# Key products in f32 on two column groups of the array, halves added at the turn

## Chip, cores and metric

One Trainium2 chip, a program on all 8 cores. The metric is the device time in microseconds of the slowest core; less is better. Three runs of the kernel before gave 1117.36, 1130.12 and 1142.9 us; their median, 1130.12 us, is its time.

## The reference, cut

One layer of a decoder, for 512 prompt rows and 8 sample rows. The change acts on the scores of the cross attention.

```python
D_MODEL = 2048; N_MEM = 256; XA_HEADS = 4; XA_HEAD_DIM = 512; D_FF = 4 * D_MODEL
u = RMSNorm(h) @ w_in                         # then four mixers, each 512 wide
h = h + mix @ w_out
# cross attention over 256 memory rows, mn = rmsnorm(mem)
k = mn @ w_k;  v = mn @ w_v
q = rmsnorm(h) @ w_q
s = einsum('bthd,bmhd->bhtm', q, k) * XA_HEAD_DIM ** -0.5
h = h + (softmax(s) @ v) @ w_o
h = h + relu(rmsnorm(h) @ w_up) ** 2 @ w_down
```

All inputs are f32.

## The kernel before

Each core owns 64 prompt rows and one sample row (65 rows, `R`), and streams all weights through a ring of eight slots of 1 MB; a unit is one such slot, four contracted tiles of 128 by 512 columns. Products with weights are made from two rounded parts: ScalarE rounds half a unit (`hi_tail`), VectorE or GpSimd subtracts it from the weights (`ring_l`), and TensorE multiplies three times for each tile, high by high, high by low and low by high. The scores of the prompt are computed as (q times the transpose of w_k) times the memory, so that for each head the 64 rows of q are multiplied with four key units. Each key unit gives one bank of 64 by 512, which ScalarE copies to `nat`, TensorE turns by four transposes and VectorE copies into `qk_t`. The order on TensorE is: the query units, the sixteen key units with the turn of unit i - 1 behind unit i, the sample scores behind unit 1, the two score products behind units 12 and 15, the products of memory and probabilities, and then the value, output, up and down units. A slot is loaded again once TensorE has used it.

Of the kernel before, what the change touches and what calls it, by code (L numbers as in the profile page):

```python
# [27 lines left out]
P = 128  # L28
# [46 lines left out]
def u_k(i):  # L75
    return U_K + i + 2 * (i >= 2)
# [19 lines left out]
OTHERS = {U_CK: "cache_kt", U_CK + 1: "cache_kt", U_MN: "mem_n", U_MN + 1: "mem_n", u_cv(0): "cache_v", u_cv(1): "cache_v",  # L96
          **{u_kv(q): "w_mem" for q in range(KG)}}

ROUNDED = [n for n in range(U_OUT, N_UNIT) if n not in OTHERS]
SLOTS_IN, SLOTS = 4, 8  # L100
SLOT = [n % SLOTS_IN if n < U_OUT else (n - U_OUT) % SLOTS for n in range(N_UNIT)]
TURN = [SLOT[:n].count(SLOT[n]) for n in range(N_UNIT)]
# [24 lines left out]
def lows(g):  # L127
# [7 lines left out]
PI_IN = 3.1415925  # L135


K_ID, K_ONE, K_TRI, K_SH, K_PM, K_SEL, K_ON64, K_U, K_TAU, K_VAL = np.cumsum(
    [0, P, P, R, 4 * R, 4 * R, P, P, W, TAU]).tolist()
N_CST = K_VAL + NT + 1  # L140

ROWS_SMALL = 24

# [1 line left out]
def constants(core):  # L145

    c = np.zeros((P, N_CST), np.float32)
    p = np.arange(P)
    c[:, K_ID:K_ID + P] = np.eye(P)
    c[:, K_ONE:K_ONE + P] = 1.0  # L150
    c[:OWN, K_TRI:K_TRI + OWN] = np.arange(OWN)[:, None] <= np.arange(OWN)[None, :]
    for d in range(4):
        for r in range(OWN):
            c[r - d if r >= d else OB + r - d, K_SH + R * d + r] = 1.0
        c[OWN if d == 0 else OB + 3 - d, K_SH + R * d + OWN] = 1.0
    for g, w in enumerate(POOL_W):
        for r in range(OWN):
            cnt = np.float32(1.0) / np.float32(min(w, OWN * core + r + 1))
            for d in range(w):
                c[r - d if r >= d else OB + r - d, K_PM + R * g + r] += cnt  # L160
            c[r, K_PM + R * g + r] -= 1.0
        c[OWN, K_PM + R * g + OWN] = np.float32(1.0 / w) - 1.0
        for d in range(1, w):
            c[OB + HIST - d, K_PM + R * g + OWN] += np.float32(1.0 / w)
    c[OWN, K_SEL:K_SEL + P] = 1.0
    c[:OWN, K_ON64:K_ON64 + P] = 1.0
    c[:W, K_U:K_U + W] = p[:W, None] < p[None, :W]
    c[:, K_TAU:K_TAU + TAU] = np.arange(TAU)
    for i in range(NT):
        c[:W, K_VAL + i] = OWN * core - (SEQ - OWN) + W * i + (W - 1 - p[:W]) >= 0  # L170
    c[:R, K_VAL + NT] = 1.0
    return c


# [17 lines left out]
def build(nc, io, outs):  # L192
# [10 lines left out]
    def at(name, shape, off, dt=F32):  # L203
        return nc.alloc_sbuf_tensor_at(name, shape, dt, offset=off)

    def new(name, shape, dt=F32):
        n = 4
        for x in shape[1:]:
            n *= x
        return at(name, shape, take(n), dt)  # L210

    with ctx:
# [113 lines left out]

        ta_h, ta_l, tb_h = (at(x, [P, KT, R], A_PO + 4160 * i, F32R) for i, x in enumerate(("ta_h", "ta_l", "tb_h")))
        tb_l = at("tb_l", [P, KT, R], A_XO, F32R)
        tg = new("tg", [P, 4, R])
        t_bf = new("t_bf", [P, KT])  # L330
        s5v = new("s5v", [P, 2, NST, NT])
# [154 lines left out]

        idn = cst[:, K_ID:K_ID + P]
        ones = cst[:, K_ONE:K_ONE + P]
        tri = cst[:, K_TRI:K_TRI + R]
        tau = cst[:, K_TAU:K_TAU + TAU]  # L490

# [3 lines left out]
        def arrived(n):  # L495

            return slot_in[SLOT[n]], 16 * (TURN[n] + 1)
# [9 lines left out]

        def tail_end(n):

            return 2 * ROUNDED.index(n) + 1  # L510

        def low_done(g):

# [177 lines left out]
        def _(act):  # L691
# [174 lines left out]
            def hi_to(g):  # L866

                for i in range(here_at[0], min(g + 1, N_TAIL)):
                    sl, w, _ = half(ROUNDED[i // 2], i % 2)
                    act.wait_ge(*arrived(ROUNDED[i // 2]))  # L870
                    if i >= HB_TAIL:
                        act.wait_ge(s.used, 2 * ROUNDED[(i - HB_TAIL) // 2] + (i - HB_TAIL) % 2 + 1)
                    go(hi_tail[i % HB_TAIL][:], ring[sl][:, w], ACT.Copy, s.w_hi)
                here_at[0] = max(here_at[0], g + 1)
# [25 lines left out]

            def nat_out(m, last, rows, scale=None):

                hi_to(tail_end(last) + 5)
                act.wait_ge(s.used, 2 * last + 2)
                if m >= 2:
                    act.wait_ge(s.nat_t, m - 1)
                kw = {} if scale is None else {"scale": scale}
                go(nat[0:rows, m % 2, :], ps[0:rows, HB[m % 4], :], ACT.Copy, s.nat_rdy, **kw)
# [3 lines left out]
            for n in range(4):  # L912
                nat_out(n, U_Q + 4 * n + 3, R, rh[:, 1:2])
            for i in range(16):
                nat_out(4 + i, u_k(i), OWN)
                if i == 4:
                    act.wait_ge(s.ss_ask, 1)
                    go(p_s[:], p_s[:], ACT.Exp, s.ss_exp)
                if i >= 14:
                    j = i - 14  # L920
                    if j:
                        hi_to(tail_end(U_MN - 1) + 4)
                    act.wait_ge(s.p_ask, j + 1)
                    go(pr[:, j, :], pr[:, j, :], ACT.Exp, s.p_exp, bias=smx[:, 2 * j:2 * j + 1],
                       accum_out=smx[:, 2 * j + 1:2 * j + 2])
# [22 lines left out]
        def _(pe):  # L948
# [221 lines left out]
            def unit(n, bank, xs, rows, first, last):  # L1170

                for hh in range(2):
                    g = tail_end(n) - 1 + hh
                    pe.wait_ge(*low_done(g))
                    for kk in (2 * hh, 2 * hh + 1):
                        w = slice(512 * (kk % 2), 512 * (kk % 2) + 512)
                        i = three(ps[0:rows, bank, :], xs[kk][0], xs[kk][1], hi_tail[g % HB_TAIL][:, w],
                                  ring_l[SLOT[n]][:, 512 * kk:512 * kk + 512], first and kk == 0, last and kk == 3)
                    i.then_inc(s.used, 1)

            def pairs(t_hi, t_lo, k0):
                return [(t_hi[:, k, :], t_lo[:, k, :]) for k in range(k0, k0 + 4)]
# [19 lines left out]
            def turn_nat(m, rows):  # L1202

                pe.wait_ge(s.nat_rdy, m + 1)
                if m >= 2:
                    pe.wait_ge(s.nat_ev, m - 1)
                for j in range(4):
                    i = pe.transpose(ps[:, TB[m % 2], rows * j:rows * j + rows], nat[0:rows, m % 2, P * j:P * j + P], idn[0:rows, 0:rows])  # L1208
                i.then_inc(s.nat_t, 1)

            def units(bank, u0, t_hi, t_lo, ready, count=KG):

                for q in range(count):
                    pe.wait_ge(*ready(q))
                    unit(u0 + q, bank, pairs(t_hi, t_lo, 4 * q), R, q == 0, q == count - 1)
# [55 lines left out]
            for i in range(16):  # L1271
                hd, m = i // 4, 4 + i
                pe.wait_ge(s.nat_rdy, m - 3)
                pe.wait_ge(s.nat_ev, hd + 1)
                unit(u_k(i), HB[m % 4], pairs(tb_h, tb_l, 4 * hd), R, True, True)
                if i:
                    turn_nat(m - 1, OWN)
                if i == 1:
                    sample_scores()
                if i == 10:  # L1280
                    sample_columns()
                if i == 12:
                    scores(0)
            turn_nat(19, OWN)
            scores(1)
            for j in range(2):
                pe.wait_ge(s.p_rdy, j + 1)
# [73 lines left out]
        def _(v):  # L1361
# [380 lines left out]
            def query(n):  # L1742
                v.wait_ge(s.nat_t, n + 1)
                w = slice(4 * n, 4 * n + 4)
                cp(t_bf[:, w], turned(TB[n % 2], R)[:, :, OWN])
                nat_turned(n, tb_h[:, w, :], tb_l[:, w, :])

            for n in range(4):
                lo_to(tail_end(U_Q + 4 * n + 3) + 3)
                if n:  # L1750
                    query(n - 1)
                else:
                    v.wait_ge(s.mt_in, 16)
                w = slice(4 * n, 4 * n + 4)
                tt(mem_t[:, w, :], mem_t[:, w, :], wide(gains[:, 3, w], NMEM), ALU.mult, s.mg_rdy)
# [29 lines left out]
                stt(x, x, smx[:, 2 * j + 1:2 * j + 2], rm_row[:], ALU.mult, ALU.mult, s.p_rdy)  # L1785

            for i in range(16):
                lo_to(tail_end(u_k(i)) + 3)
                if i:
                    keys(i - 1)  # L1790
                if i == 1:
                    sample_softmax()
                if i == 7:
                    v.wait_ge(s.ss_exp, 1)
                    step(v.tensor_reduce(smx[0:1, 8:12], p_s[:], AX.X, ALU.add))
                    step(v.reciprocal(smx[0:1, 8:12], smx[0:1, 8:12]))
                    tt(p_s[:], p_s[:], wide(smx[0:1, 8:12], NMEM), ALU.mult, s.ss_rdy)
                if i == 11:
                    v.wait_ge(s.zero, 4)
                    v.wait_ge(s.pst_done, 1)  # L1800
                    cp(ps_z[:].rearrange("p a b c -> p (a b) c")[:, :, OWN], ps[:, 6, 0:8], s.psz_ev)
                if i == 13:
                    softmax(0)
            keys(15)
            probabilities(0)
            softmax(1)
            probabilities(1)
            for j in range(2):
# [189 lines left out]
```

## Time and profile before

| | |
|---|---|
| time, median of 3 | 1130.12 us |
| span of the profiled execution, slowest core (core 4) | 1134.2 us |
| spans of the 8 cores | 1101.5 to 1134.2 us |
| mean granted clock, cores 0 to 3 and 4 to 7 | 0.965 and 0.921 |
| PE busy | 1010.0 us, 89% |
| DVE busy | 791.9 us, 70% |
| ACT busy | 608.2 us, 54% |
| POOL busy | 420.8 us, 37% |
| moved by DMA | 285.35 MB, mean 252 GB/s |
| chain that ended last | PE 50%, DVE 8%, DMA 5% |

PE is TensorE's matmuls, PEld its loads of weights, DVE VectorE, ACT ScalarE, POOL GpSimd. A matmul's record is longer than the step from one matmul to the next, since they are pipelined, so the cost of one in a sequence is read from the starts. An f32 matmul appears as two instructions. Granted clock 1.00 is the level of 2.4 GHz.

### The profile page before, as it was taken

Reading aid. Unit: us, or ns where it says so; the run is one execution under the profiler, and the core shown is the slowest. Engines: PE = TensorE matmul, PEld = TensorE weight load, DVE = VectorE, ACT = ScalarE, POOL = GpSimd, SP = SyncE. Lnnn points to the kernel's source line nnn. Section 1 sums busy time; section 2 is a strip of 40 time slices with the busy share of each in tenths; the row PEclk is TensorE's granted clock in tenths of the full one; section 3 lists DMA queues with packets and bytes.
Section 4 is the critical chain, followed back from the end, with each engine's and each line's share of the span. In section 5 each row is a group of like instructions: output and inputs, shape, how many; then the busy total and the mean of one; then the engine's idle time right before and its main releaser. Section 6 shows DMA issues by size and latency. Waiting matters only on the chain.

```text
span 1134.2 us, 11719 instructions; the slowest of 8 cores (1101.5 to 1134.2 us)
## 1 busy us (share of the span) xinstructions
PE 1010.0 (89%) x4350; PEld 616.8 (54%) x4350; DVE 791.9 (70%) x822; ACT 608.2 (54%) x671; POOL 420.8 (37%) x213
## 2 busy tenths in 40 slices
PE   2849999878888779999989998899999999999996
PEld 1527977544544345545675554455555555555453
DVE  5737458687948878858437789657667588987665
ACT  3237410334535456737426675656566567776663
POOL 3114421246461653422103344523333245554342
PEclk9869999979998887878889999988888899999999
DMA  9551422573669787968409999989889799999994
GB/s 283 166 151 58 149 112 75 159 246 120 233 217 297 254 276 232 326 243 294 180 6 315 340 343 328 344 288 317 301 293 331 264 340 324 342 341 335 344 337 157
DMA packets 41104, 285.35 MB, mean 252 GB/s; under 512 B 5053, under 2 KB 5597, under 8 KB 8059
## 3 DMA queue, kind: packets, MB, share of 16 engines
q1 hardware_dynamic: 37608, 265.13, 68.8%
q0 software_dynamic: 2288, 12.25, 3.4%
q10 hardware_dynamic: 1152, 7.23, 2.1%
q8 instruction: 35, 0.57, 0.2%
q14 instruction: 21, 0.17, 0.0%
HBM read 282.76 MB, written 1.82 MB: 251 GB/s over the span
## 4 chain that ended last, share of the span: by engine, by line
PE 50%; DVE 8%; DMA 5%; issue 4%; ACT 3%; POOL 2%; DVEq 0%; ACTq 0%; POOLq 0%
PE ps L950 49%; DVE ring_l L1680 6%; DMA ring<-in_w 5%; ACT hi_tail L698 2%; POOL ring_l L661 2%; PE ps L1208 1%; DVE h L1365 1%; DVE ta_l L1365 0%; POOL gwx L636 0%; DVE h L1374 0%; DVE tg L1365 0%; DVE m_ssd L1365 0%; DVE mix_h L1377 0%; ACT nat L698 0%; ACT junk L895 0%
## 5 line engine op out<-in xcount | busy, mean ns | idle before, releaser
L698 ACT ACTIVATE hi_tail<-ring 128x1024 fp32r<-128x1024 f32 x416 | 434.9, 1058 | 236.0 <-PE ps L950 202.3
L1680 DVE TENSOR_TENSOR ring_l<-ring,hi_tail 128x1024 fp32r<-128x1024 f32 x308 | 457.3, 1523 | 124.6 <-ACT hi_tail L698 122.2
L661 POOL TENSOR_TENSOR ring_l<-ring,hi_tail 128x1024 fp32r<-128x1024 f32 x108 | 290.7, 2694 | 444.3 <-ACT hi_tail L698 444.2
L950 PE MATMUL ps<-hi_tail,ta_h 128*65 128x512 f32 x320 | 138.7, 433 | 5.3 <-POOL ring_l L661 3.4
L950 PE MATMUL ps<-hi_tail,ta_l 128*65 128x512 f32 x320 | 136.4, 426 | 0.0
L950 PE MATMUL ps<-ring_l,ta_h 128*65 128x512 f32 x320 | 136.3, 426 | 0.0
L950 PE MATMUL ps<-hi_in,xp_h 128*112 128x512 f32 (+2 forms) x192 | 71.6, 373 | 41.9 <-POOL ring_l L588 21.1
L950 PE MATMUL ps<-hi_tail,hid_h 128*65 128x512 f32 x256 | 101.6, 397 | 6.8 <-POOL ring_l L661 4.6
L950 PE MATMUL ps<-ring_l,hid_h 128*65 128x512 f32 x256 | 100.7, 393 | 0.0
L950 PE MATMUL ps<-hi_tail,hid_l 128*65 128x512 f32 x256 | 100.6, 393 | 0.0
L588 POOL TENSOR_TENSOR ring_l<-ring,hi_in 128x1024 fp32r<-128x1024 f32 (+1 forms) x24 | 51.4, 2142 | 119.1 <-ACT hi_in L698 119.0
L698 ACT ACTIVATE hi_in<-ring 128x1024 fp32r<-128x1024 f32 (+1 forms) x38 | 36.6, 968 | 93.5 <-PE ps L950 92.6
L950 PE MATMUL ps<-ring_l,xp_h 128*112 128x512 f32 (+2 forms) x192 | 70.5, 367 | 0.0
L950 PE MATMUL ps<-hi_in,xp_l 128*112 128x512 f32 (+2 forms) x192 | 70.4, 367 | 0.0
L950 PEld LDWEIGHTS ps<-hi_tail,ta_h 128*65 128x65 f32 x320 | 48.2, 151 | 40.7 <-issue 5.5
L950 PEld LDWEIGHTS ps<-hi_tail,ta_l 128*65 128x65 f32 x320 | 48.0, 150 | 34.4 <-issue 1.4
L950 PEld LDWEIGHTS ps<-ring_l,ta_h 128*65 128x65 f32 x320 | 48.1, 150 | 32.7 <-issue 2.1
L950 PEld LDWEIGHTS ps<-hi_in,xp_h 128*115 128x115 f32 (+1 forms) x192 | 35.8, 187 | 50.9 <-POOL ring_l L588 43.3
L950 PE MATMUL ps<-hi_tail,tb_h 128*65 128x512 f32 x128 | 54.4, 425 | 3.8 <-DVE ring_l L1680 3.8
L950 PEld LDWEIGHTS ps<-hi_tail,hid_h 128*65 128x65 f32 x256 | 34.6, 135 | 39.4 <-POOL ring_l L661 12.3
L950 PE MATMUL ps<-hi_tail,tb_l 128*65 128x512 f32 x128 | 53.4, 417 | 0.0
L950 PE MATMUL ps<-ring_l,tb_h 128*65 128x512 f32 x128 | 53.3, 417 | 0.0
(341 smaller groups left out, 1507.3 us busy)
## 6 DMA issues: line engine op xcount, KB each, us to landing
ring<-in_w SPq DMA_DIRECT2D x236, 1024.0 KB, 8.3
ring<-in_w_mem SPq DMA_DIRECT2D x4, 1024.0 KB, 7.2
xp_t<-in_xp_t SPq DMA_DIRECT2D x4, 920.0 KB, 14.8
xn<-in_xn ACTq DMA_DIRECT2D x4, 920.0 KB
ring<-in_w_bc SPq DMA_DIRECT2D x4, 528.0 KB, 7.0
xn<-in_mem_n ACTq DMA_DIRECT2D x2, 1024.0 KB
mem_t<-in_mem_t POOLq DMA_DIRECT2D x1, 2048.0 KB, 9.9
ring<-in_cache_kt SPq DMA_DIRECT2D x2, 1024.0 KB, 7.6
```

The source lines that it names most:

```text
L588: pool.tensor_tensor(ring_l[i][:, w], ring[i][:, w], hi_in[g % HB_IN][:, 0:n].bitcast(F32), ALU.subtract).then_inc(s.lo_p, 1)
L661: pool.tensor_tensor(ring_l[sl][:, w], ring[sl][:, w], hi_tail[i % HB_TAIL][:].bitcast(F32), ALU.subtract).then_inc(s.lo_p, 1)
L698: act.activation(out, in_, func, **kw).then_inc(sm, 1)
L950: return pe.matmul(bank_ap, lhsT, rhs, start=start, stop=stop, skip_group_check=share)
L1208: i = pe.transpose(ps[:, TB[m % 2], rows * j:rows * j + rows], nat[0:rows, m % 2, P * j:P * j + P], idn[0:rows, 0:rows])
L1365: step(v.tensor_tensor(out, a, b, op), sm)
L1680: v.tensor_tensor(ring_l[sl][:, w], ring[sl][:, w], hi_tail[i % HB_TAIL][:].bitcast(F32), ALU.subtract).then_inc(s.lo_v, 1)
```

## The change

The sixteen key units leave the list of rounded units: their weights are multiplied as they arrive, in f32, with an f32 copy of q (`tb_f`). Of the four contracted tiles of a unit, 0 and 2 go to partitions 0 to 63 of the bank and 1 and 3 to partitions 64 to 127. ScalarE copies all 128 partitions to `nat`. In place of four transposes there are four f32 matmuls that have `nat` as weights and a constant of 128 by 64 (`fold`: two identities of 64, one above the other), which turn the block and add its halves. ScalarE and VectorE no longer round or subtract for the key units, and the points where they work ahead move.

```diff
@@ -96,7 +96,8 @@
 OTHERS = {U_CK: "cache_kt", U_CK + 1: "cache_kt", U_MN: "mem_n", U_MN + 1: "mem_n", u_cv(0): "cache_v", u_cv(1): "cache_v",
           **{u_kv(q): "w_mem" for q in range(KG)}}
 
-ROUNDED = [n for n in range(U_OUT, N_UNIT) if n not in OTHERS]
+KEY_UNITS = [u_k(i) for i in range(16)]
+ROUNDED = [n for n in range(U_OUT, N_UNIT) if n not in OTHERS and n not in KEY_UNITS]
 SLOTS_IN, SLOTS = 4, 8
 SLOT = [n % SLOTS_IN if n < U_OUT else (n - U_OUT) % SLOTS for n in range(N_UNIT)]
 TURN = [SLOT[:n].count(SLOT[n]) for n in range(N_UNIT)]
@@ -135,9 +136,9 @@
 PI_IN = 3.1415925
 
 
-K_ID, K_ONE, K_TRI, K_SH, K_PM, K_SEL, K_ON64, K_U, K_TAU, K_VAL = np.cumsum(
-    [0, P, P, R, 4 * R, 4 * R, P, P, W, TAU]).tolist()
-N_CST = K_VAL + NT + 1
+K_ID, K_ONE, K_TRI, K_SH, K_PM, K_SEL, K_ON64, K_U, K_TAU, K_VAL, K_FOLD = np.cumsum(
+    [0, P, P, R, 4 * R, 4 * R, P, P, W, TAU, NT + 1]).tolist()
+N_CST = K_FOLD + OWN
 
 ROWS_SMALL = 24
 
@@ -169,6 +170,7 @@
     for i in range(NT):
         c[:W, K_VAL + i] = OWN * core - (SEQ - OWN) + W * i + (W - 1 - p[:W]) >= 0
     c[:R, K_VAL + NT] = 1.0
+    c[:, K_FOLD:K_FOLD + OWN] = p[:, None] % OWN == np.arange(OWN)[None, :]
     return c
 
 
@@ -326,6 +328,7 @@
 
         ta_h, ta_l, tb_h = (at(x, [P, KT, R], A_PO + 4160 * i, F32R) for i, x in enumerate(("ta_h", "ta_l", "tb_h")))
         tb_l = at("tb_l", [P, KT, R], A_XO, F32R)
+        tb_f = at("tb_f", [P, KT, R], A_PO + 8320)
         tg = new("tg", [P, 4, R])
         t_bf = new("t_bf", [P, KT])
         s5v = new("s5v", [P, 2, NST, NT])
@@ -486,6 +489,7 @@
 
         idn = cst[:, K_ID:K_ID + P]
         ones = cst[:, K_ONE:K_ONE + P]
+        fold = cst[:, K_FOLD:K_FOLD + OWN]
         tri = cst[:, K_TRI:K_TRI + R]
         tau = cst[:, K_TAU:K_TAU + TAU]
 
@@ -507,7 +511,7 @@
 
         def tail_end(n):
 
-            return 2 * ROUNDED.index(n) + 1
+            return 2 * sum(i <= n for i in ROUNDED) - 1
 
         def low_done(g):
 
@@ -900,7 +904,7 @@
 
             def nat_out(m, last, rows, scale=None):
 
-                hi_to(tail_end(last) + 5)
+                hi_to(tail_end(last) + (5 if last < U_Q + 12 or last > U_MN else 0))
                 act.wait_ge(s.used, 2 * last + 2)
                 if m >= 2:
                     act.wait_ge(s.nat_t, m - 1)
@@ -912,7 +916,7 @@
             for n in range(4):
                 nat_out(n, U_Q + 4 * n + 3, R, rh[:, 1:2])
             for i in range(16):
-                nat_out(4 + i, u_k(i), OWN)
+                nat_out(4 + i, u_k(i), P)
                 if i == 4:
                     act.wait_ge(s.ss_ask, 1)
                     go(p_s[:], p_s[:], ACT.Exp, s.ss_exp)
@@ -1208,6 +1212,23 @@
                     i = pe.transpose(ps[:, TB[m % 2], rows * j:rows * j + rows], nat[0:rows, m % 2, P * j:P * j + P], idn[0:rows, 0:rows])
                 i.then_inc(s.nat_t, 1)
 
+            def key_unit(n, bank, k0):
+
+                pe.wait_ge(*arrived(n))
+                for kk in range(4):
+                    x = slice(OWN * (kk % 2), OWN * (kk % 2) + OWN)
+                    i = mm(ps[x, bank, :], tb_f[:, k0 + kk, 0:OWN], slot(n)[:, 512 * kk:512 * kk + 512], kk < 2, kk >= 2, True)
+                    if kk % 2:
+                        i.then_inc(s.used, 1)
+
+            def fold_nat(m):
+
+                pe.wait_ge(s.nat_rdy, m + 1)
+                pe.wait_ge(s.nat_ev, m - 1)
+                for j in range(4):
+                    i = mm(ps[:, TB[m % 2], OWN * j:OWN * j + OWN], nat[:, m % 2, P * j:P * j + P], fold, True, True)
+                i.then_inc(s.nat_t, 1)
+
             def units(bank, u0, t_hi, t_lo, ready, count=KG):
 
                 for q in range(count):
@@ -1272,16 +1293,16 @@
                 hd, m = i // 4, 4 + i
                 pe.wait_ge(s.nat_rdy, m - 3)
                 pe.wait_ge(s.nat_ev, hd + 1)
-                unit(u_k(i), HB[m % 4], pairs(tb_h, tb_l, 4 * hd), R, True, True)
+                key_unit(u_k(i), HB[m % 4], 4 * hd)
                 if i:
-                    turn_nat(m - 1, OWN)
+                    fold_nat(m - 1)
                 if i == 1:
                     sample_scores()
                 if i == 10:
                     sample_columns()
                 if i == 12:
                     scores(0)
-            turn_nat(19, OWN)
+            fold_nat(19)
             scores(1)
             for j in range(2):
                 pe.wait_ge(s.p_rdy, j + 1)
@@ -1743,10 +1764,10 @@
                 v.wait_ge(s.nat_t, n + 1)
                 w = slice(4 * n, 4 * n + 4)
                 cp(t_bf[:, w], turned(TB[n % 2], R)[:, :, OWN])
-                nat_turned(n, tb_h[:, w, :], tb_l[:, w, :])
+                cp(tb_f[:, w, :], turned(TB[n % 2], R), s.nat_ev)
 
             for n in range(4):
-                lo_to(tail_end(U_Q + 4 * n + 3) + 3)
+                lo_to(tail_end(U_Q + 4 * n + 3) + (3 if n < 3 else 0))
                 if n:
                     query(n - 1)
                 else:
@@ -1785,7 +1806,6 @@
                 stt(x, x, smx[:, 2 * j + 1:2 * j + 2], rm_row[:], ALU.mult, ALU.mult, s.p_rdy)
 
             for i in range(16):
-                lo_to(tail_end(u_k(i)) + 3)
                 if i:
                     keys(i - 1)
                 if i == 1:
@@ -1803,6 +1823,7 @@
                     softmax(0)
             keys(15)
             probabilities(0)
+            lo_to(tail_end(u_k(15)) + 3)
             softmax(1)
             probabilities(1)
             for j in range(2):
```

## Rows read from the trace of the kernel before

**Rows 1.** Timeline of TensorE, core 0: start, time, instruction, count.

```profile
483.81 0.42 PE L950 MATMUL ps<-hi_tail,tb_h 128*65 128x512 f32 x1
...
489.15 0.39 PE L950 MATMUL ps<-hi_tail,tb_l 128*65 128x512 f32 x1
489.47 0.46 PE L1208 MATMUL ps<-cst,nat 64*128 64x64 f32 x4
...
491.16 7.07 PE L950 MATMUL ps<-ring,t_bf 128*1 128x256 f32 x32 [0.59 <-DVE rm_row L1377]
```

**Rows 2.** Groups by form, core 4: count, then busy and mean ns.

```profile
L950 PE MATMUL ps<-u5t,b_im 128*128 128x65 f32 x32 | 4.2, 275 | 0.0
```

**Rows 3.** Windows, core 4: length, busy (count) by engine, clock, DMA share, GB/s.

```profile
480.00:520.00 40.00, 37.91 (x157) 19.73 (x156) 25.13 (x28) 21.36 (x25) 9.49 (x4) 0.79 0.75 264
520.00:560.00 40.00, 40.00 (x175) 25.69 (x174) 23.35 (x28) 20.36 (x25) 10.12 (x4) 0.81 0.56 199
...
600.00:620.00 20.00, 20.00 (x88) 11.74 (x87) 15.23 (x11) 15.82 (x16) 7.49 (x3) 1.00 1.00 325
```

## The prediction

> The change acts in the stage of the sixteen key units. There TensorE sets the pace: in the stretch from 520 to 560 us it is busy all 40 us, while the transfer engines are at 0.56, so time taken from TensorE there moves everything behind it [rows 3].
>
> Before, a unit is 12 rounded matmuls. On core 0, 24 of them start from 483.81 to 489.15, 0.232 us each, 2.8 us for a unit, and the four transposes hold the engine some 0.5 us more: 3.3 us at full clock [rows 1].
>
> After, a unit is 4 f32 matmuls. The sample scores are f32 with 256 columns, two instructions each, and 32 instructions take 7.07 us: 0.44 us for a matmul of 256 columns, so 0.88 us for 512 [rows 1]. In sequence that makes 3.5 us; if the two column groups work side by side, 1.8 us. I add 0.2 us for the start of a unit, an estimate. The fold needs four f32 matmuls of 64 columns with full weights, eight instructions. Their nearest rows, 32 instructions in 4.2 us, give 0.13 us each, so about 1.1 us where the transposes took 0.5 [rows 2]. Side by side the sum is 3.1 us against 3.3, sixteen times 0.2, some 3 us; at the lower clock of core 4 (0.81) perhaps 6 us. The roundings and subtractions that ScalarE and VectorE lose were covered already, and the transfers cannot give more than that: right after, they are at 1.00 [rows 3].
>
> The strongest way to slower: the two column groups do not overlap, a unit takes 3.5 + 0.2 + 1.1 = 4.8 us, and sixteen times 1.5 us more end at 1155 us.
>
> I give side by side two chances in three. Prediction: 1125 us, range 1107 to 1153; faster by over 2% 0.06, within 2% 0.74, slower by over 2% 0.20.

## The result and the profile after

The changed kernel took 1106.6 us (median of four runs, 1105.22 to 1166.07) against 1126.28 us for the kernel before (median of four). The ratio is 0.9881, with a 95% interval of 0.984 to 0.9921: faster by 1.2%, inside the band of 2%. It was measured twice more, each time beside the kernel before on one chip: 0.9921 (0.9879 to 0.9963) and 0.9905 (0.9886 to 0.9924). (Executions in which one half of the chip had a visibly lower clock, such as that of 1166.07 us, are left out of every ratio.)

| slowest core's page | before | after |
|---|---|---|
| span | 1134.2 us | 1104.4 us |
| PE busy | 1010.0 us | 969.9 us |
| ACT busy | 608.2 us | 575.0 us |
| mean DMA rate | 252 GB/s | 258 GB/s |

The two spans may not be subtracted: the core of the page before ran at a mean granted clock of 0.909, that after at 0.958. On cores 0 to 3, where both traces have 0.956 to 0.965, the medians are 1107.1 and 1100.7 us.

The timeline of TensorE on core 0 after the change, start, time and count, against [rows 1]:

```profile
478.27 0.46 PE L1212 MATMUL ps<-cst,nat 65*128 65x65 f32 x4 [0.53 <-ACT nat L702]
478.66 3.65 PE L954 MATMUL ps<-ring,tb_f 128*64 128x512 f32 x16
482.24 1.11 PE L954 MATMUL ps<-cst,nat 128*128 128x64 f32 x8
...
484.43 7.07 PE L954 MATMUL ps<-ring,t_bf 128*1 128x256 f32 x32 [0.58 <-DVE rm_row L1398]
491.43 1.94 PE L954 MATMUL ps<-ring,tb_f 128*64 128x512 f32 x8
493.30 1.10 PE L954 MATMUL ps<-cst,nat 128*128 128x64 f32 x8
494.33 1.94 PE L954 MATMUL ps<-ring,tb_f 128*64 128x512 f32 x8
```

A unit is now eight instructions, and the fold starts 493.30 - 491.43 = 1.87 us behind the first of them; the next unit starts 1.03 us later. A unit with its turn is 2.90 us. The same two steps of the kernel before, at full clock on core 2 (its timeline, later than the stretch of [rows 1]), are 498.37 - 495.45 = 2.92 and 0.38 us, together 3.30:

```profile
495.45 0.45 PE L950 MATMUL ps<-hi_tail,tb_h 128*65 128x512 f32 x1
...
498.37 0.46 PE L1208 MATMUL ps<-cst,nat 64*128 64x64 f32 x4
498.75 0.45 PE L950 MATMUL ps<-hi_tail,tb_h 128*65 128x512 f32 x1
```

Windows of core 4 after, columns as in [rows 3]:

```profile
480.00:520.00 40.00, 39.69 (x216) 19.50 (x216) 11.04 (x19) 8.25 (x12) 0.00 (x0) 1.00 0.98 333
520.00:560.00 40.00, 35.93 (x169) 27.22 (x168) 12.99 (x26) 10.07 (x19) 2.64 (x2) 0.91 0.36 133
```

VectorE and ScalarE do less than half of what they did from 480 to 520 us, and the transfers run at 0.98 instead of 0.75. Part of this difference is the clock (0.79 there before). The second window covers other work than before.

### The profile page after: what moved, and what is told of

It is laid out like the page before. It is cut to its first block, busy times and chain, and to the rows that moved or that the text cites. A ratio compares the mean times of both kernels' runs of the same rounds, so it can differ in the third digit from the quotient of the medians.

```text
span 1104.4 us, 11615 instructions; the slowest of 8 cores (1097.4 to 1104.4 us)
## 1 busy us (share of the span) xinstructions
PE 969.9 (88%) x4350; PEld 587.5 (53%) x4350; DVE 778.1 (70%) x794; ACT 575.0 (52%) x639; POOL 418.9 (38%) x205
## 4 chain that ended last, share of the span: by engine, by line
PE 42%; DVE 13%; DMA 5%; POOL 4%; issue 4%; ACT 3%; DVEq 0%; ACTq 0%; POOLq 0%
PE ps L954 41%; DVE ring_l L1701 9%; DMA ring<-in_w 5%; POOL ring_l L665 3%; ACT hi_tail L702 2%; DVE mem_t L1386 1%; DVE ta_l L1386 1%; DVE h L1386 1%; PE ps L1212 0%; POOL gwx L640 0%; DVE tg L1386 0%; DVE h L1395 0%; DVE m_ssd L1386 0%; DVE mix_h L1398 0%; ACT nat L702 0%
## 5 line engine op out<-in xcount | busy, mean ns | idle before, releaser
L1701 DVE TENSOR_TENSOR ring_l<-ring,hi_tail 128x1024 fp32r<-128x1024 f32 x284 | 436.2, 1579 | 98.4 <-ACT hi_tail L702 97.2
L702 ACT ACTIVATE hi_tail<-ring 128x1024 fp32r<-128x1024 f32 x384 | 399.8, 1058 | 182.6 <-PE ps L954 142.5
L954 PE MATMUL ps<-hi_tail,ta_h 128*65 128x512 f32 x320 | 129.5, 405 | 13.5 <-POOL ring_l L665 8.3
L954 PE MATMUL ps<-ring_l,ta_h 128*65 128x512 f32 x320 | 127.4, 398 | 0.0
L954 PE MATMUL ps<-hi_tail,ta_l 128*65 128x512 f32 x320 | 127.4, 398 | 0.0
L954 PEld LDWEIGHTS ps<-hi_tail,ta_h 128*65 128x65 f32 x320 | 44.0, 138 | 48.8 <-POOL ring_l L665 11.1
L954 PEld LDWEIGHTS ps<-hi_tail,ta_l 128*65 128x65 f32 x320 | 43.9, 137 | 31.3 <-issue 1.2
L954 PE MATMUL ps<-ring_l,xo_h 128*80 128x512 f32 (+1 forms) x128 | 51.7, 404 | 0.0
L954 PEld LDWEIGHTS ps<-hi_tail,hid_l 128*65 128x65 f32 x256 | 34.6, 135 | 24.3
L954 PEld LDWEIGHTS ps<-ring_l,hid_h 128*65 128x65 f32 x256 | 34.7, 136 | 21.7
```

Source lines behind the costliest of these rows:

```text
L702: act.activation(out, in_, func, **kw).then_inc(sm, 1)
L954: return pe.matmul(bank_ap, lhsT, rhs, start=start, stop=stop, skip_group_check=share)
L1701: v.tensor_tensor(ring_l[sl][:, w], ring[sl][:, w], hi_tail[i % HB_TAIL][:].bitcast(F32), ALU.subtract).then_inc(s.lo_v, 1)
```

## Experiments

Theory A: the time of TensorE for one unit decides, and it falls because two column groups work side by side. Theory B: the gain is the work taken from ScalarE and VectorE, and the start of a unit on arrival.

### The changed kernel beside the others

> The changed kernel as it is, beside the next three on one chip. Both theories: about 0.988 of the kernel before by the times already taken; the undisturbed cores of the two traces differ by only some 8 us, so 0.992 would be the size that the key stage by itself explains. A unit with its fold at 2.90 us, against 3.30 with its transposes before.

Ratio 0.9921 (0.9879 to 0.9963). In an undisturbed stretch of this trace a unit is 2.90 us too.

### All four tiles in one column group

```diff
-x = slice(OWN * (kk % 2), OWN * (kk % 2) + OWN)
-mm(ps[x, bank, :], tb_f[...], slot(n)[...], kk < 2, kk >= 2, True)
+mm(ps[0:OWN, bank, :], tb_f[...], slot(n)[...], kk == 0, kk == 3, True)
...
-fold_nat(m - 1)
+turn_nat(m - 1, OWN)
...
-nat_out(4 + i, u_k(i), P)
+nat_out(4 + i, u_k(i), OWN)
```

The last two lines let ScalarE copy 64 partitions instead of 128.

> Key units in f32, unrounded, but all four tiles into partitions 0 to 63, one column group, and the four transposes back in place of the fold; the result stays the same. Theory A (TensorE's time for a unit decides, and the two groups overlap): a unit takes 3.5 us and the transposes 0.4, 3.9 us against 2.90 changed and 3.30 before, so 16 us above the changed kernel and about 9 us above the kernel before, ratio near 1.008. Theory B (the gain is that ScalarE and VectorE no longer round, and units start on arrival): about the time of the changed kernel, ratio near 0.99.

Ratio 1.0097 (1.0047 to 1.0148). Its timeline, TensorE, core 2:

```profile
495.51 3.65 PE L954 MATMUL ps<-ring,tb_f 128*64 128x512 f32 x8
499.09 0.46 PE L1212 MATMUL ps<-cst,nat 64*128 64x64 f32 x4
499.48 3.65 PE L954 MATMUL ps<-ring,tb_f 128*64 128x512 f32 x8
```

The same eight instructions take 499.09 - 495.51 = 3.58 us in one group and 1.87 us in two. With the transposes the unit is 3.97 us. So f32 with no overlap loses, although ScalarE and VectorE have as little to do as in the changed kernel. B cannot be the whole story.

### The fold replaced by the four transposes

```diff
-fold_nat(m - 1)
+turn_nat(m - 1, OWN)
```

> The changed kernel with the four transposes of partitions 0 to 63 in place of the fold, so that the odd tiles of each unit are multiplied but left out of the sum. Theory A: the fold's 1.03 us becomes 0.39, so sixteen times 0.64, 10 us below the changed kernel, ratio near 0.98. Theory B, or transfers that set the pace of the stage: no faster than the changed kernel, ratio near 0.99.

Ratio 0.983 (0.9783 to 0.9878), some 10 us below the changed kernel, as A has it. Its timeline, TensorE, core 2:

```profile
495.30 1.94 PE L954 MATMUL ps<-ring,tb_f 128*64 128x512 f32 x8
497.17 0.46 PE L1212 MATMUL ps<-cst,nat 64*128 64x64 f32 x4
497.56 1.94 PE L954 MATMUL ps<-ring,tb_f 128*64 128x512 f32 x8
```

A unit is 2.26 us here. The transfers did not hold it up: from 470 to 550 us TensorE waits for a transfer on none of the eight cores.

### The rounding left out alone

```diff
-mm(ps[x, bank, :], tb_f[...], slot(n)[...], kk < 2, kk >= 2, True)
+w = ta_h[:].rearrange("p a b -> p (a b)")[:, 512 * (kk % 2):512 * (kk % 2) + 512]
+three(ps[0:R, bank, :], tb_h[:, k0 + kk, :], tb_l[:, k0 + kk, :], w, w, kk == 0, kk == 3)
...
-fold_nat(m - 1)
+turn_nat(m - 1, OWN)
...
-nat_out(4 + i, u_k(i), P)
+nat_out(4 + i, u_k(i), OWN)
...
-cp(tb_f[:, w, :], turned(TB[n % 2], R), s.nat_ev)
+nat_turned(n, tb_h[:, w, :], tb_l[:, w, :])
```

This is an edit of the changed kernel, so it also keeps the moved points where ScalarE and VectorE work ahead: what it measures is the two together.

> The rounding and subtracting of key units left out alone: for each unit, started when its slot has arrived, TensorE still makes its twelve one-pass matmuls of 512 columns, with columns of the rounded residual rows (already on the core) in place of the key weights, and the four transposes. So the key products are left out and the scores are not those of the reference. Theory A (TensorE's time for a unit decides): the unit stays at 3.30 us; what is left is the 1 us by which the last query bank is copied sooner and a few short waits for subtracted halves, so 1 to 3 us below the kernel before, ratio 0.997 to 1.000. Theory B (the work taken from ScalarE and VectorE, and starts on arrival, bring the gain): as fast as the changed kernel, ratio near 0.99.

Ratio 0.9927 (0.9887 to 0.9968): more than A allowed, and by itself what B said. Its unit stayed at 3.3 us (TensorE, core 1):

```profile
498.36 0.46 PE L1212 MATMUL ps<-cst,nat 64*128 64x64 f32 x4
...
501.69 0.46 PE L1212 MATMUL ps<-cst,nat 64*128 64x64 f32 x4
```

One interval was too wide, and the changed kernel had been measured on another chip. So three more runs were made together.

### The three kernels beside each other

> The kernel before, unchanged, for a second trace of it beside the next two. By the first trace, on cores of full clock: 123.9 us from the first output unit to the first key unit, 102.3 from there to the first value unit, 324.8 from there to the first down unit. If the work taken from ScalarE and VectorE helps outside the key stage as well, the last of these is longer here than the 323.7 us of the kernel without rounding; if not, it is the same.

> The rounding of key units left out alone, again, with more rounds (the key products are left out, as in the run before). Theory A: the stage gives 2 to 4 us, ratio near 0.997. Theory B: it carries the gain, ratio near 0.992. A third: both carry it, some 5 us here and 4 us by the faster unit, ratio near 0.995.

> The changed kernel beside the one without rounding on one chip. Theory A: about 6 us below it (sixteen times 0.40), less what a lower clock takes back, ratio to the kernel before near 0.991. Theory B: no difference between the two. The third: 4 us below it.

The kernel before took 1135.86 us on this chip. Without rounding the ratio is 0.9964 (0.9948 to 0.9979), that is 4.1 us less; the whole change has 0.9905 (0.9886 to 0.9924), 10.8 us less. The third expectation came closest, with the faster unit worth more than it said: 0.0059 of 1135.86 us is 6.7 us, close to A's 6. Both intervals are clear of each other.

Where the parts lie is read from first starts by tile on core 1 (duration min, median, max, then first and last start), first output unit and first value unit: the kernel before,

```profile
L950 PE MATMUL ps<-hi_tail,mix_h x64: 387/397/690, 350.1 to 415.9; 128*65 128x512 f32 x64
L950 PE MATMUL ps<-hi_tail,pm_t x64: 388/432/801, 580.0 to 631.8; 128*65 128x512 f32 x64
```

without rounding,

```profile
L954 PE MATMUL ps<-hi_tail,mix_h x64: 387/397/690, 357.5 to 422.3; 128*65 128x512 f32 x64
L954 PE MATMUL ps<-hi_tail,pm_t x64: 388/432/797, 584.3 to 635.5; 128*65 128x512 f32 x64
```

and the whole change:

```profile
L954 PE MATMUL ps<-hi_tail,mix_h x64: 387/398/689, 354.3 to 419.1; 128*65 128x512 f32 x64
L954 PE MATMUL ps<-hi_tail,pm_t x64: 388/432/796, 574.0 to 625.4; 128*65 128x512 f32 x64
```

That is 229.9, 226.8 and 219.7 us. The same over all eight cores, with the stages behind (means in us, from the same kind of rows):

| stage | before | without rounding | whole |
|---|---|---|---|
| first output unit to first value unit | 230.1 | 226.6 | 219.4 |
| first value unit to first down unit | 342.6 | 342.0 | 341.6 |
| first down unit to the end | 197.0 | 197.6 | 197.7 |

All of the gain arises ahead of the value units. What TensorE waited for from 440 to 575 us on core 1 (total, times, longest), in the kernel before,

```profile
PE ps L1208 <- ACT nat L698: 2.8, 2, 1.5
PE ps L950 <- DVE ring_l L1680: 2.2, 3, 1.3
```

and without rounding, where no wait for `ring_l` is left on this core:

```profile
PE ps L1212 <- ACT nat L702: 0.8, 2, 0.5
```

The first wait shrank by 2.0 us on every core, 1.0 us at each of two copies. The last query bank was copied behind rounded halves of key units, which are gone without rounding. The last key bank was copied behind rounded halves of value units, and these are not gone but moved. ScalarE, and TensorE's wait for it, in the kernel before,

```profile
544.59 1.05 ACT L698 ACTIVATE hi_tail<-ring 128x1024 fp32r<-128x1024 f32 x1
545.96 1.06 ACT L698 ACTIVATE hi_tail<-ring 128x1024 fp32r<-128x1024 f32 x1 [0.31 <-PE ps L950]
546.92 0.57 ACT L698 ACTIVATE nat<-ps 64x512 f32<-64x512 f32 x1
547.54 0.46 PE L1208 MATMUL ps<-cst,nat 64*128 64x64 f32 x4 [1.29 <-ACT nat L698]
```

and without rounding:

```profile
550.77 0.59 ACT L702 ACTIVATE nat<-ps 64x512 f32<-64x512 f32 x1 [2.64 <-PE ps L954]
551.26 3.88 ACT L702 ACTIVATE hi_tail<-ring 128x1024 fp32r<-128x1024 f32 x4
551.41 0.49 PE L1212 MATMUL ps<-cst,nat 64*128 64x64 f32 x4 [0.26 <-ACT nat L702]
```

The wait for `ring_l` was 0.5 to 2.2 us before, 1.0 us in the mean, and at most 0.9 us without rounding, 0.2 us in the mean. Of the 1.0 us, 0.45 us is one wait inside the key units, on every core; the rest lies among the query units ahead, which are rounded in all three kernels, and there it may be chance. Together that is 2.8 of the 3.5 us by which this stage became shorter; where the rest lies was not traced. No run moved the points of work ahead alone, so how much of the 4.1 us the kernel before could have had by a new order alone is not shown; the 1.0 us at the last key bank is of that kind.

## Why the prediction was right, and where it was not

The forecast was 1125 us from 1130.12, 0.5% faster, with 1107 to 1153 us as its range, and 74 in 100 for a change within 2%. The direction and the band were right, and the size was less than half of what was measured: 1.2% at first (ratio 0.9881, 0.984 to 0.9921), 0.95% in the comparison with the narrowest interval (0.9905, 0.9886 to 0.9924). The median itself, 1106.6 us, lies a hair under the range; the ratio applied to the earlier 1130.12 us gives 1116.7 us, inside it.

**The main cause.** TensorE sets the pace of the stage, and its time for a key unit with its turn fell from 3.30 to 2.90 us: sixteen times 0.40, 6.4 us. Beside a version of the changed kernel that multiplies twelve times for each unit as before and only leaves out the rounding and subtracting, with the unit still at 3.3 us, the changed kernel was 6.7 us faster (ratios 0.9905 and 0.9964 to the same 1135.86 us). The reason for the shorter unit is that the two column groups overlap. The eight instructions of a unit take 3.58 us when all go to one group and 1.87 us when they alternate between two, a factor of 1.91. With all tiles in one group and the transposes in place of the fold the kernel took 1.0097 of the time before (1.0047 to 1.0148), slower, with the rounding gone all the same. The Trainium skill, in "TensorEngine Tiling (Array Packing)", section "Key Properties", says that "Different tiles can execute LdWeights and Matmul in parallel", and its section "Theoretical Speedup" gives up to 2 for a dimension of at most 64; the trace agrees, with 1.91.

**What held.** The forecast held that side by side was likelier than in sequence (two chances in three), and it was so. It held that TensorE and not the transfers limits the stage: when the fold was replaced by the cheaper transposes, which leaves out the odd tiles, a unit went to 2.26 us and the kernel to 0.983 of the time before (0.9783 to 0.9878), some 10 us below the changed kernel. The fold was priced at 1.1 us from a row of 32 instructions in 4.2 us, and took 1.03; the old unit with its transposes was put at 3.3 us, and took 3.30. The way to slower (no overlap, 4.8 us for a unit) did not come; when all tiles are put into one group, with the transposes and so without the fold's price, a unit is 3.97 us and the kernel slower.

**The term that was mis-sized.** "3.1 us against 3.3, sixteen times 0.2". The multiplication was put at 1.8 us, and a further 0.2 us, for which no row was given, at the start of a unit; it took 1.87 us in all, and the fold 0.07 us less than forecast. Read instruction by instruction, the eight start in pairs, and a pair follows the last pair after 0.422 us, so four pairs are 1.69 us, and 0.18 us goes where the unit begins and ends: the addition was about right, and the multiplications were put too long. The difference of 0.2 is a difference of two numbers near 3, so 0.2 us too much in one of them halved it: 3 us where 6.4 were to be had. The forecast of 5 us less lies between these 3 us and "at the lower clock of core 4 (0.81) perhaps 6 us", and the 6 does not follow: in the kernel before, a unit with its turn took 3.72 us on core 4 at a granted clock of 0.81 against 3.30 us at 1.00, so 0.2 us would have become 0.23 us and sixteen of them 3.6 us.

**The step that failed.** The forecast put nothing on the roundings and subtractions that ScalarE and VectorE lose, since they "were covered already". They were covered inside the stage but for one short wait, and not at its two ends. Without the rounding and subtracting, and with the order of the work done ahead that goes with it, but with the twelve multiplications kept, the ratio was 0.9964 (0.9948 to 0.9979), 4.1 us less. Before, ScalarE rounded ahead for key units and only then copied the last query bank, and rounded ahead for value units and only then copied the last key bank. TensorE waited 2.8 us for these two copies. In the version without rounding it waited 0.8 us: the key units are no longer rounded, and the value units are rounded behind the copy, which is a matter of order and not of work saved. Inside the stage, TensorE waited once for a subtracted half, 0.45 us on every core, and not at all without them. The rest of the 4.1 us was not traced, apart from waits among the query units that differ from core to core. The trace of the kernel before showed the first of the two copies, on core 0 ahead of the last transposes of the queries:

```profile
483.55 0.46 PE L1208 MATMUL ps<-cst,nat 65*128 65x65 f32 x4 [1.53 <-ACT nat L698]
```

**A row that was misread.** The forecast says that the transfers cannot give more because "right after, they are at 1.00". Its row is of 600 to 620 us. In between, on the same core of the same trace, they all but stand still for 20 us (the last two figures are their busy share and GB/s):

```profile
570.00:580.00 10.00, 6.51 (x32) 5.28 (x31) 2.97 (x7) 0.60 (x2) 2.63 (x2) 0.99 0.00 0
580.00:590.00 10.00, 10.00 (x41) 8.49 (x40) 3.87 (x8) 3.61 (x9) 0.00 (x0) 0.84 0.01 2
590.00:600.00 10.00, 10.00 (x40) 6.29 (x38) 5.09 (x9) 3.29 (x9) 0.00 (x0) 1.00 0.41 118
```

With the transfers idle there, nothing held back the time saved ahead of the value units, and none of it was lost behind them: with the two kernels beside each other, the mean from the first value unit to the first down unit was 342.6 us before and 341.6 after.

**The sum as measured.** 6.4 us by the unit and 4.1 us by the work left out or moved make 10.5 us; the changed kernel was 10.8 us faster beside the kernel before.

## What to carry to other kernels

Where the rows of a product fill at most half of the array, an f32 product in two column groups can beat three rounded ones in sequence, but only together with what puts the halves together again: here 1.05 us were saved on a unit's multiplications (2.92 to 1.87) and 0.65 given back at the fold (0.38 to 1.03). When a gain is the small difference of two large terms, an allowance of 0.2 us is as large as the gain itself, so say how the result moves without it. An engine that is covered on average is still on the path at the first and last item of a stage, where work done ahead stands in front of the one copy that somebody waits for: look there for its waits before calling it free. Half of the 2.0 us that these copies gave back came from a new order and not from less work.

## What the runs showed of the hardware that was not expected

Two column groups overlap fully for f32, whose matmul is two instructions, with even and odd tiles alternating in program order. Read instruction by instruction at full clock, the eight of a unit start in pairs, 0.006 to 0.007 us apart, and a pair follows the last pair after 0.422 us. In one group each instruction follows the last after 0.429 us, so two take 0.858 us, 2.03 times as long. The 1.91 of a whole unit is less because of its two ends.

The change between a unit in two groups and the fold with full weights costs time whenever it comes. The fold starts 0.52 us behind the last pair of a unit instead of 0.42, and the next unit 0.20 us behind the last instruction of the fold instead of 0.11; the first step behind each change is longer by another 0.05 us. Four pairs and eight instructions of the fold at their own pace would be 2.58 us; a unit with its fold takes 2.90. So 0.32 us of it, sixteen times 5.1 us, lie at the changes. Two units with no fold between them (core 0) show it too, with 482.24 - 478.66 = 3.58 us where twice 1.87 would be 3.74:

```profile
478.66 3.65 PE L954 MATMUL ps<-ring,tb_f 128*64 128x512 f32 x16
482.24 1.11 PE L954 MATMUL ps<-cst,nat 128*128 128x64 f32 x8
```

The kernel before pays at its transposes of 64 by 64: they start 0.33 us behind the last product, whose usual step is 0.23 (core 2). The transposes of 65 by 65 behind the query units start 0.24 us behind theirs, with no such addition (core 0):

```profile
498.04 0.40 PE L950 MATMUL ps<-hi_tail,tb_l 128*65 128x512 f32 x1
498.37 0.46 PE L1208 MATMUL ps<-cst,nat 64*128 64x64 f32 x4
...
481.37 0.39 PE L950 MATMUL ps<-hi_tail,ta_l 128*65 128x512 f32 x1
481.61 0.41 PE L1208 MATMUL ps<-cst,nat 65*128 65x65 f32 x4
```

The Trainium skill, in "TensorEngine Tiling (Array Packing)", section "Key Properties", says that changing the mode drains the engine. The trace agrees in so far as steps lengthen by 0.10 us at such changes; how much of the 0.32 us is a drain, no run here separates. An estimate from 3.74 - 3.58: two units and then two folds in a row would save 0.16 us on each of eight pairs of units, 1.3 us in all, and what the folds save would come on top. This was not tried.

The clock falls inside this stage with the shorter units as well. Timeline and windows of the changed kernel, core 2, run beside the version without rounding:

```profile
512.63 1.10 PE L954 MATMUL ps<-cst,nat 128*128 128x64 f32 x8
513.67 2.04 PE L954 MATMUL ps<-cst,p_s 1*128 1x1 f32 x16
515.64 3.48 PE L954 MATMUL ps<-ring,tb_f 128*64 128x512 f32 x8
519.05 1.10 PE L954 MATMUL ps<-cst,nat 128*128 128x64 f32 x8
520.09 1.94 PE L954 MATMUL ps<-ring,tb_f 128*64 128x512 f32 x8
```

```profile
500.00:510.00 10.00, 10.00 (x56) 4.77 (x53) 3.86 (x6) 1.94 (x4) 0.00 (x0) 1.00 0.99 342
510.00:520.00 10.00, 10.00 (x56) 5.83 (x55) 0.85 (x2) 1.64 (x3) 0.00 (x0) 0.83 0.97 321
516.00:517.00 1.00, 1.00 (x4) 0.24 (x2) 0.00 (x0) 0.00 (x0) 0.00 (x0) 0.50 0.88 311
```

One unit takes 3.48 instead of 1.94 us, in the window where the mean granted clock is 0.83 rather than 1.00. Within it the granted clock is 0.50 from 516 to 518 us, the lower level of 1.2 GHz, and the unit costs 1.5 us more on this core. Ahead of it TensorE was busy without a gap, all 10 us of the window before.
